# Longer rows for the normalised tokens and the late mixture tiles in a two-layer diffusion backbone

**Trace summary.** How to read it: one execution, slowest core, us unless ns; L and a number is a source line. 1 busy time by engine, 2 the same in 40 slices (tenths; PEclk the granted TensorE clock), 3 DMA queues, 4 the chain that set the end, 5 groups by cost and what they waited for, 6 DMA issues and landing times. The chain is left out here.

```text
span 3459.2 us, 49584 instructions
## 1 busy us (share of the span) xinstructions
PE 3401.4 (98%) x18300; PEld 2866.4 (83%) x18300; DVE 2283.8 (66%) x3536; ACT 1254.0 (36%) x2128; POOL 1009.4 (29%) x1121
## 2 busy tenths in 40 slices
PE   8999999999999999999999999999999999999998
PEld 4888888888888888888888788889998788888886
DVE  6574567886278888888855533478992666656566
ACT  4332356776241111111113532366772322222222
POOL 1232310011423333333334211410014344343433
PEclk9999999999999999999999999999999999999999
DMA  6455462122112222222110424462112111111111
GB/s 245 146 185 195 143 195 66 53 69 69 44 49 73 73 73 73 73 73 73 55 37 31 169 87 151 151 204 52 50 50 87 37 55 42 49 49 42 49 42 61
DMA packets 96241, 304.30 MB, mean 88 GB/s; under 512 B 11872, under 2 KB 38624, under 8 KB 93920
## 3 DMA queue, kind: packets, MB, share of 16 engines
q1 hardware_dynamic: 96096, 302.34, 26.6%
HBM read 239.12 MB, written 63.18 MB: 87 GB/s over the span
## 5 line engine op out<-in xcount | busy, mean ns | idle before, releaser
L131 POOL TENSOR_TENSOR wlo<-raw,whi 128x256 fp32r<-128x256 f32 x516 | 508.7, 1017 | 920.8 <-ACT whi L119 918.8
L2285 DVE SCALAR_TENSOR_TENSOR xT<-down_acc,mod,xT 128x512 f32<-128x512 f32 (+1 forms) x800 | 515.9, 696 | 222.5 <-PE down_acc L192 220.1
L2006 POOL TENSOR_TENSOR hid_lo<-y,hid_hi 128x256 fp32r<-128x256 f32 (+1 forms) x189 | 161.4, 886 | 642.8 <-ACT hid_hi L2182 642.8
L2171 ACT ACTIVATE up<-up_acc 128x512 f32<-128x512 f32 (+1 forms) x210 | 116.0, 554 | 613.9 <-PE up_acc L192 613.7
L190 PE MATMUL up_acc<-mix_hi,whi 128*128 128x512 f32 (+1 forms) x875 | 327.8, 375 | 1.4 <-ACT up L2171 0.7
L192 PE MATMUL up_acc<-mix_hi,wlo 128*128 128x512 f32 (+1 forms) x875 | 326.2, 373 | 0.0
L191 PE MATMUL up_acc<-mix_lo,whi 128*128 128x512 f32 (+1 forms) x875 | 325.1, 372 | 0.0
L191 PE MATMUL up_acc<-late_lo,whi 128*128 128x512 f32 (+1 forms) x860 | 317.6, 369 | 0.0
L192 PE MATMUL up_acc<-late_hi,wlo 128*128 128x512 f32 (+1 forms) x860 | 317.2, 369 | 0.0
L190 PE MATMUL up_acc<-late_hi,whi 128*128 128x512 f32 (+1 forms) x860 | 317.1, 369 | 0.0
L192 PE MATMUL down_acc<-hid_hi,first_wlo 128*128 128x512 f32 (+1 forms) x825 | 314.4, 381 | 0.0
(11 more groups left out here) (334 smaller groups left out, 7618.9 us busy)
## 6 DMA issues: line engine op xcount, KB each, us to landing
raw<-in_w_rest SPq DMA_DIRECT2D x112, 512.0 KB, 3.7
norm_buf<-in_w_ada SPq DMA_DIRECT2D x52, 768.0 KB, 4.4
first_raw<-in_w_rest SPq DMA_DIRECT2D x57, 512.0 KB, 3.7
proj_scratch<-stage SPq DMA_DIRECT2D x18, 640.0 KB, 5.0
raw<-in_w_first SPq DMA_DIRECT2D x21, 512.0 KB, 5.9
ada_raw<-in_w_ada SPq DMA_DIRECT2D x6, 1536.0 KB, 13.8
xT<-proj_scratch SPq DMA_DIRECT2D x4, 1920.0 KB, 9.1
xT<-in_xT SPq DMA_DIRECT2D x8, 640.0 KB, 24.9
```

What stands on the lines that cost most here:

```text
L131: m = nc.gpsimd.tensor_tensor(self.lo[k][:, x:x + 256], self.raw[k][:, x:x + 256], self.hi[k][:, x:x + 256].bitcast(f32), ALU.subtract)
L2006: m = nc.gpsimd.tensor_tensor(hid_lo[:, x:z], y[1][:, x:z], hid_hi[:, x:z].bitcast(f32), ALU.subtract)
L2171: nc.scalar.activation(up[half][:, pc:pc + w], ub[c][:, :w], ACT.Copy).then_inc(up_evac, 1)
L2285: nc.vector.scalar_tensor_tensor(xs, db[g % DB][:, :w], mod_of(layer, 5, m, c), xs, ALU.mult, ALU.add).then_inc(added, 1)
```

**Timings so far.**

- time, median of 3 runs: 3461.1 us (3457.73 to 3461.8)
- span of the profiled execution, first to last instruction: 3459.2 us
- TensorE matmul busy in that span: 3401.4 us (98%), 18300 matmuls
- weight loads busy: 2866.4 us (83%)
- VectorE / ScalarE / GpSimd busy: 66% / 36% / 29%
- mean granted TensorE clock: 0.995 of full speed

**Task.**

```python
hx = modulate(rms_norm(x, norm1_w[i]), mx[0], mx[1])
hc = modulate(rms_norm(ctx, norm1_w[i]), mc[0], mc[1])
... = split_proj(hx, w_in[i])            # one input projection
...                                      # retention, latent attention, grouped attention
mix_x = jnp.concatenate([o_ret, merge_heads(o_mla), merge_heads(o_gqa)], axis=-1) @ w_out[i]
...
x = x + mx[2] * mix_x
x = x + mx[5] * conv_ffn(modulate(rms_norm(x, norm2_w[i]), mx[3], mx[4]),
                         ffn_w_up[i], ffn_conv_w[i], ffn_conv_b[i], ffn_w_down[i])
```

**Modification.** The rows of h_hi, h_lo, late_hi and late_lo become 12 floats (48 bytes) longer than the 1280 tokens that they hold. The padding is never read or written. Feature block k of h then begins 48·k bytes further on within 512 bytes than block 0, and the same holds for the four late blocks. Tensors allocated behind h begin 768 bytes later, those behind late 384 bytes later. mix, the ring's weights and all instructions keep their form.

```diff
     EARLY = 4
+    SKEW = 12
...
-                        whole = [s.sb(x, [P, KB, TOK], f32r) for x in ("h_hi", "h_lo")]
-                        hi, lo = ([x[:, k, :] for k in range(KB)] for x in whole)
+                        whole = [s.sb(x, [P, KB, TOK + SKEW], f32r) for x in ("h_hi", "h_lo")]
+                        hi, lo = ([x[:, k, :TOK] for k in range(KB)] for x in whole)
...
-                late = [seg.sb(x, [P, KB - EARLY, TOK], f32r) for x in ("late_hi", "late_lo")]
-                hi, lo = ([x[:, k, :] for k in range(EARLY)] + [y[:, k, :] for k in range(KB - EARLY)]
+                late = [seg.sb(x, [P, KB - EARLY, TOK + SKEW], f32r) for x in ("late_hi", "late_lo")]
+                hi, lo = ([x[:, k, :] for k in range(EARLY)] + [y[:, k, :TOK] for k in range(KB - EARLY)]
```

**After the run.** The edit hardly moved the run time (+0.23%).

The changed kernel takes 3466.4 us (median), the kernel before 3459.27 us beside it: ratio 1.0023, 95% interval 1.0015 to 1.0030, so 7.2 us slower. The profiled execution after spans 3467.5 us (before 3459.2). The granted clock is 0.996 (before 0.995), the number of matmuls is the same, and the waits of TensorE are the same to within 2 us. What grew is the time of matmuls. The medians lie 7.2 us apart and the two profiled executions 8.3, because single executions of one kernel spread over 4 to 6 us, and the profiled ones are among the longer.

The account below looks back on a forecast made before the run. The prediction took TensorE to bound the kernel throughout. Late +9.9 us and h +4.2 us gave at most +14 us, of which it took +9, forecasting 3470 us, range 3451 to 3481.

Parts of the forecast that it names:

- TensorE sets the end, and only the place of rows changes: Whole kernel: TensorE busy 3401 of 3459 us, so each matmul's nanosecond reaches the end; no instruction, byte or wait removed.
- Fast pairs are those whose rows lie alike within 512 bytes, not those on the same side of the memory: 512-column matmuls: moving and weight rows alike within 512 bytes take about 390 ns, others 395 to 406.
- It is the place, not the longer row and not the step from block to block: Late and h with the ring's weights: matmul time depends on where rows lie; only first blocks keep the good place.
- Late +9.9 us, with its first block unharmed: Late with the ring's weights: of about 2640 512-column matmuls, 3/4 lose up to 5 ns, +9.9 us.
- the sum: Losses of late, +9.9 us, and h, +4.2 us, added to +14 us at most.
- h +4.2 us: h with the ring's weights: of 960 matmuls, 7/8 lose 5 ns, +4.2 us.
- the way to a faster kernel: Hidden rows with the first unit's weights: 1980 matmuls gain 5 ns, no loss elsewhere, 3451 us; chance of faster 0.17.
- +9 instead of the full +14: Whole kernel: +9 us taken from at most +14, as some places may be harmless or memory side the cause.
- harmless places: Late and h blocks: some of their new places within 512 bytes may cost nothing, a reason for +9 us.
- the side as the cause: Matmul pairs: memory side, not place within 512 bytes, may decide speed, giving no change; chance of same time 0.30.

**Why the prediction was right, and where it was off.**

The main cause of the 7.2 us (3459.3 to 3466.4): the change took the moving rows of late and h out of the place within 512 bytes that they shared with the weight rows. With the same place a 512-column matmul follows the last in 227 ns in the median; after the change late and h need 233. Over 2640 matmuls of late and 1008 of h the change cost 12.0 and 4.2 us in the profiled executions; the hidden rows, shifted by the way, gave back 4.8, mix 1.6 and the matmuls of 256 columns 1.4. That leaves 8.4 us, against a profiled span that grew by 8.3 and a median that grew by 7.2.

- **TensorE sets the end, and only the place of rows changes.** Right. The sum of the distances between matmul starts grew by 8.4 us, the span by 8.3, at a granted clock of 0.995 and 0.996.
- **Fast pairs are those whose rows lie alike within 512 bytes, not those on the same side of the memory.** Right, but it was only an inference when it was made: both readings fitted the trace before, so it was a choice that the trace had not decided. With the whole left-hand side moved by 384 bytes, so that all rows and weights lie alike, the pairs that cross the sides became fast too (mix with the ring's weights from 235.2 to 230.4 ns in the mean, 389 instead of 395 ns long), and the kernel took 3433.7 us instead of 3459.0.
- **It is the place, not the longer row and not the step from block to block.** Right. With rows as long as before and every block of late and h 48 bytes later, the kernel still took 3468.9 us, +9.9.
- **Late +9.9 us, with its first block unharmed.** Blocks 1 to 3 cost 10.0 us, as the sum had it. The step that failed is the first block, which was to keep its good place and cost nothing: it cost 2.0 us, and late 12.0 in all. The low part begins where the high part ends, so late_lo moved by 192 bytes within 512 and h_lo by 384 already in block 0; with the low parts put back, block 0 cost 0.6 us. In the MLP's first product its three passes went from 230.3, 233.3 and 230.3 ns to 233.5, 235.3 and 235.5. Only the second of them moves late_lo. The other two move late_hi, which in block 0 had not moved, so the pace of a matmul hangs on its neighbours' places too; for the same reason block 0, behind the slow mix, had not been at 227 ns before; with mix alike too, it was (226.7).
- **h +4.2 us.** 4.2 measured, in part by luck: the sum had 5 ns on 840 matmuls (7/8 of 960), the trace shows 4.2 ns in the mean over 1008, from 230.8 to 235.0, with the first block among the losers.
- **The hidden rows stood outside the sum**, as the way to a faster kernel, with 5 ns to gain on 1980 matmuls if they fell into the good place. The sum lacked the term: the shift by 384 bytes brought them from 424 and 456 to 296 and 328 within 512, not to 480, where their weights lie; they gained 2.4 ns all the same, 4.8 us in all, from one place unlike their weights' to another. With late and h lengthened but the hidden rows kept, these stayed at 238.3 ns and the kernel took 3471.0 us. Moved alone to the place of their weights they gain 7.8 ns, and the kernel took 3442.1 us, so what the prediction put at 5 ns and 10 us is worth 17.
- **+9 instead of the full +14.** Near the measured 7.2 by luck, for the two reasons given (harmless places, or the side as the cause) are not what happened: late and h lost 16.2 us, more than the +14 that the sum called the most, and 7.8 us came back elsewhere, the hidden rows first.

What stays open: how a different place delays a matmul. That the next weight load, which runs under the matmul, gets in its way was argued and not shown; the runs show only that the time depends on the place of one row against the other, and on the places of the matmuls around it. Why mix gained 1.6 us, and why one unlike place of the hidden rows is better than another, is open too. Distances of 48 bytes and its multiples, of 128 (mix against the ring) and of 24 to 184 (the hidden rows) were slow on the whole; a distance of exactly 256 bytes was not tried, so the place that counts may be that within 256 bytes as well as that within 512.

**What to carry to other kernels.**

When TensorE is busy nearly all the time, compare the mean matmul duration of the same shape over the tensors that feed it: 390 beside 395 ns was the whole trace of an effect worth 25 us, 406 that of one worth 17 (measured apart, not together), and both were there before anything was changed. In a kernel like this one (float32 split into passes, 512 columns, a new weight load for each matmul) try to start moving rows and the weight rows they are multiplied with at the same address within 512 bytes, and look also at what an allocation shifts behind it: 384 bytes of padding ahead of everything made this kernel 0.7% faster, 48 bytes in each row 0.2% slower.

**What the runs showed of the hardware that was not expected.**

- Matmuls settle into the fast pace and leave it, so the pace is not a matter of one pair of rows alone. Before the change, late's block 0 (behind mix, a slow pair) went at 230 to 233 ns and blocks 1 to 3 at 227 to 228, though all four lie alike with their weights; with mix alike too, all four blocks go at 227. The Trainium skill, page "TensorE: Matmul & The Clock Gate", section "Step-by-step: what each phase is for", says that loading the next tile's weights takes no read bandwidth from the running matmul. No run shows that the load is what disturbs. If it is, the trace disagrees: the same 512 columns of late took 227 ns between starts or 233 (medians), and only where rows lie had changed.
- The slowest single case was the last of the three passes over the hidden rows: before the change 276 of 672 took about 257 ns to the next start, nearly all the others 228 to 233; with the hidden rows alike, none did, and the median is 227.
- At 256 columns the place hardly matters: late with the ring's weights took 120.1 ns before and 119.3 after, the hidden rows 120.5 before and 117.9 when alike.
